# Sums of picked rows ahead of token tile 1's query, in pairs of picks, with row buffers released pick by pick

## The diff under test

The eight projections of token tile 1's query move from ahead of the first `weigh` to behind the first eight, one behind each, and their copies on ScalarE likewise; the two groups of late scores follow behind the ninth and tenth `weigh`. Picks are summed in pairs where they were summed in fours (the last eight singly, as before). `rows_used` now counts single picks, and GpSimd waits for the one pick that last used the buffer. The first 36 picks go round the first 12 buffers; the two buffers on the query weights join at pick 36 and wait for head 3 of tile 1, where they joined at pick 12 and waited for head 7. The diagonal matrices keep their eight places; ScalarE rewrites a place once the four picks that had that half of them have been summed.

```diff
+        EARLY = len(FREE_ROWS + ROWS_OF_XO)
+        FIRST_ROUNDS = 3 * EARLY
+        def row_of(j):
+            return j % EARLY if j < FIRST_ROUNDS else (j - FIRST_ROUNDS + EARLY) % NROWS
+        ROUND, LAST_USE, last_of, times = [], [], {}, {}
+        for j in range(TT * PH * TOPK):
+            s = row_of(j)
+            times[s] = times.get(s, 0) + 1
+            ROUND.append(times[s])
+            LAST_USE.append(last_of.get(s))
+            last_of[s] = j
-        SPREADS = [(j, QUAD) for j in range(0, LAST_QUAD, QUAD)] + [(j, 1) for j in range(LAST_QUAD, TT * PICKS_OF)]
+        SPREADS = [(j, 2) for j in range(0, LAST_QUAD, 2)] + [(j, 1) for j in range(LAST_QUAD, TT * PICKS_OF)]
...
             turn_rows(1)
-            for head in range(PH):
-                project_head(head, 1)
...
-                                              rhs=picked_rows[j % NROWS][:, D + 512 * c:D + 512 * c + 512],
+                                              rhs=picked_rows[row_of(j)][:, D + 512 * c:D + 512 * c + 512],
...
-                mm.then_inc(S("rows_used"), 1)
+                    mm.then_inc(S("rows_used"), 1)
...
                 weigh(k)
-                if k < 2:
-                    late_scores(k)
+                if k < PH:
+                    project_head(k, 1)
+                elif k < PH + 2:
+                    late_scores(k - PH)
...
             take_rows(1)
-            for head in range(PH):
-                read_pq(head, 1)
...
-                    act.wait_ge(S("rows_used"), min(k - 1, first // QUAD - 1))
+                    act.wait_ge(S("rows_used"), QUAD * (first // QUAD - 1))
...
-                if QUAD * (k + 2) in FIRST_PICK[1:-1]:
-                    exp_gates(FIRST_PICK.index(QUAD * (k + 2)))
+                ahead = SPREADS[k][0] + 2 * QUAD
+                if ahead in FIRST_PICK[1:-1]:
+                    exp_gates(FIRST_PICK.index(ahead))
                 spread_weights(k)
-                if k < 2:
-                    copy_scores(k)
-                if k == FIRST_OUT + 1:
+                if 1 <= k < PH + 1:
+                    read_pq(k - 1, 1)
+                elif PH + 1 <= k < PH + 3:
+                    copy_scores(k - PH - 1)
+                if SPREADS[k][0] == QUAD * (FIRST_OUT + 1):
                     square_final(0)
...
-                dve.wait_ge(S(f"rows_in_{j % NROWS}"), 16 * (j // NROWS + 1))
+                dve.wait_ge(S(f"rows_in_{row_of(j)}"), 16 * ROUND[j])
...
-                if j == len(FREE_ROWS + ROWS_OF_XO):
-                    pool.wait_ge(S("pq_done"), PH * TT)
-                if j >= NROWS:
-                    pool.wait_ge(S("rows_used"), (j - NROWS) // QUAD + 1)
+                if j == FIRST_ROUNDS:
+                    pool.wait_ge(S("pq_done"), PH + 4)
+                if LAST_USE[j] is not None:
+                    pool.wait_ge(S("rows_used"), LAST_USE[j] + 1)
```

More of the change, by code:

```diff
@@ L2084, in _ @@
             for k in range(len(SPREADS)):
-                if QUAD * (k + 2) in FIRST_PICK[1:-1]:
-                    exp_gates(FIRST_PICK.index(QUAD * (k + 2)))
+                ahead = SPREADS[k][0] + 2 * QUAD
+                if ahead in FIRST_PICK[1:-1]:
+                    exp_gates(FIRST_PICK.index(ahead))
                 spread_weights(k)
-                if k < 2:
-                    copy_scores(k)
-                if k == FIRST_OUT + 1:
+                if 1 <= k < PH + 1:
[3 more added lines that the diff above has]
+                if SPREADS[k][0] == QUAD * (FIRST_OUT + 1):
                     square_final(0)
-                if k == FIRST_OUT + 3:
+                if SPREADS[k][0] == QUAD * (FIRST_OUT + 3):
                     store(0)
@@ L2644, in dot @@
             def dot(j):
-                dve.wait_ge(S(f"rows_in_{j % NROWS}"), 16 * (j // NROWS + 1))
-                row = picked_rows[j % NROWS][:, 0:D]
+                dve.wait_ge(S(f"rows_in_{row_of(j)}"), 16 * ROUND[j])
+                row = picked_rows[row_of(j)][:, 0:D]
                 nc.vector.scalar_tensor_tensor(out=row, in0=row, scalar=1.0, in1=xg[:, j // PICKS_OF, :], op0=ALU.mult, op1=ALU.mult,
@@ L2650, in add_picked @@
             def add_picked(t):
-                dve.wait_ge(S("rows_used"), QUADS // TT * (t + 1))
+                dve.wait_ge(S("rows_used"), PICKS_OF * (t + 1))
                 for c in range(2):
@@ L2686, in _ @@
             for c, summed in enumerate((S("first_half_summed"), S("rows_used"))):
-                dve.wait_ge(summed, (TT, len(SPREADS))[c])
+                dve.wait_ge(summed, (TT, TT * PICKS_OF)[c])
                 cols = slice(512 * c, 512 * c + 512)
@@ L2766, in _ @@
                     pool.wait_ge(S("tile_done"), tile_no["xo", 1, 1] + 1)
-                if j == len(FREE_ROWS + ROWS_OF_XO):
-                    pool.wait_ge(S("pq_done"), PH * TT)
-                if j >= NROWS:
-                    pool.wait_ge(S("rows_used"), (j - NROWS) // QUAD + 1)
-                nc.gpsimd.indirect_dma_start(out=picked_rows[j % NROWS], out_offset=None, in_=w["peer_rows"],
+                if j == FIRST_ROUNDS:
+                    pool.wait_ge(S("pq_done"), PH + 4)
+                if LAST_USE[j] is not None:
+                    pool.wait_ge(S("rows_used"), LAST_USE[j] + 1)
+                nc.gpsimd.indirect_dma_start(out=picked_rows[row_of(j)], out_offset=None, in_=w["peer_rows"],
                                              in_offset=bass.IndirectOffsetOnAxis(ap=pick_rows[:, j:j + 1], axis=0)).then_inc(
-                                                 S(f"rows_in_{j % NROWS}"), 16)
+                                                 S(f"rows_in_{row_of(j)}"), 16)
         @block.sync
```

## The program it belongs to

```python
def peer_ffn(hn, wq, subkeys, down, up):
    q = (xt @ wq).reshape(N, H, 2, PEER_DKEY // 2)
    s = jnp.einsum('nhpd,hpkd->nhpk', q, subkeys)
    s_half, i_half = lax.top_k(s, K)                       # K = 16, H = 8
    ...                                                    # 16 best sums of pairs: eidx, top_s
    gate = jax.nn.softmax(top_s, axis=-1)
    def chunk(args):                                       # 128 tokens at a time
        xc, ec, gc = args
        act = jax.nn.gelu(jnp.einsum('cd,chkd->chk', xc, down[ec])) * gc
        return jnp.einsum('chk,chkd->cd', act, up[ec])
```

## Where the time went without the edit

| what | before |
|---|---|
| median of 3 runs | 1742.04 us |
| the profiled execution's own time | 1740.99 us |
| its span in the trace | 1739.0 us |
| mean granted TensorE clock | 0.916 |
| busy: PE, DVE, ACT, POOL | 81%, 42%, 26%, 18% of the span |
| DMA | 552.54 MB, mean 318 GB/s |
| of it the indirect DMAs (queue q0) | 268.45 MB, 37.3% of 16 engines' span |
| chain that ended last, largest parts | PE 42%, DMA 35%, DVE 13% |

### Profiler output for the unedited kernel

The page is one execution under the profiler, slowest core; times in us unless marked ns, Lnnn a source line. Parts: engine busy times, 40 slices in busy tenths (PEclk is TensorE's granted clock), DMA queues, the critical chain, the costliest instruction groups (busy, mean ns, idle before and its releaser), DMA issues.

```text
span 1739.0 us, 17695 instructions
## 1 busy us (share of the span) xinstructions
PE 1412.0 (81%) x6721; PEld 821.1 (47%) x6721; DVE 734.5 (42%) x1639; ACT 460.0 (26%) x1192; POOL 319.5 (18%) x295
## 2 busy tenths in 40 slices
PE   6999997675775767889999998687777788787787
PEld 5988663332332332447985767333333333333333
DVE  4663241000000000123754417377677675848444
ACT  4454021011100101232644321322322323232323
POOL 3000010000000000001000003254444444444442
PEclk9999989888887887999999999898999989988989
DMA  9534349999999999953412306789999999999996
GB/s 341 197 140 155 112 177 422 421 421 422 421 422 422 421 421 421 420 204 128 161 26 98 132 1 260 272 354 422 421 421 422 421 421 421 422 421 421 413 422 272
DMA packets 84276, 552.54 MB, mean 318 GB/s; under 512 B 13085, under 2 KB 15826, under 8 KB 18398
## 3 DMA queue, kind: packets, MB, share of 16 engines
q1 hardware_dynamic: 36432, 263.57, 37.5%
q0 software_dynamic: 36864, 268.45, 37.3%
q10 hardware_dynamic: 10894, 19.37, 3.2%
HBM read 550.29 MB, written 1.06 MB: 317 GB/s over the span
## 4 chain that ended last, share of the span: by engine, by line
PE 42%; DMA 35%; DVE 13%; ACT 4%; issue 2%; POOL 1%; SPq 1%; PEldq 0%; PEld 0%; DVEq 0%; ACTq 0%
DMA arena<-in_w_dram 22%; DMA arena<-in_peer_rows_dram,small 13%; PE bank L866 11%; PE bank L1605 10%; DVE arena L2647 5%; PE bank L1093 4%; PE bank L732 4%; PE bank L1177 2%; PE bank L1011 2%; PE bank L1553 1%; ACT arena L2060 1%; POOL arena L2771 1%; SPq L2808 1%; PE bank L1533 1%; PE bank L544 1%
## 5 line engine op out<-in xcount | busy, mean ns | idle before, releaser
L1605 PE MATMUL bank<-arena 128*128 128x512 f32 x1024 | 506.8, 655 | 134.0 <-ACT arena L2060 134.0
L1605 PEld LDWEIGHTS bank<-arena 128*128 128x128 f32 x1024 | 209.6, 209 | 429.3 <-issue 257.8
L2771 POOL DMA_INDIRECT arena<-in_peer_rows_dram,small x256 | 293.3, 1146 | 607.3 <-PE bank L1605 282.7
L2647 DVE SCALAR_TENSOR_TENSOR arena<-arena 128x1024 f32<-128x1024 f32 x256 | 312.8, 1225 | 210.5 <-DMA arena<-in_peer_rows_dram,small 207.9
L1093 PE MATMUL bank<-arena 128*32 128x512 f32 x1536 | 229.0, 750 | 139.6 <-DMA arena<-in_w_dram 138.0
L1093 PEld LDWEIGHTS bank<-arena 128*32 128x32 f32 x1536 | 63.3, 133 | 276.7 <-issue 274.7
L2261 DVE TENSOR_TENSOR arena<-arena,bank 128x512 f32<-128x512 f32 x8 | 5.5, 688 | 303.9 <-PE bank L1112 303.9
L2052 ACT ACTIVATE small<-small 128x4 f32<-128x4 f32 (+1 forms) x70 | 14.3, 205 | 431.2 <-DVE arena L2647 431.1
L2757 POOL MEMSET arena<- 128x1536 f32 x3 | 4.0, 1376 | 551.9 <-PE bank L732 551.9
L826 DVE TENSOR_TENSOR slot_lo<-arena,w_in_hi 128x2048 fp32r<-128x2048 f32 x28 | 63.9, 2290 | 51.4 <-ACT w_in_hi L798 51.0
L2060 ACT ACTIVATE arena<-ident,small 128x128 f32<-128x128 f32 x256 | 82.5, 390 | 2.6 <-PE bank L1605 0.3
(11 more groups left out here) (422 smaller groups left out, 1658.8 us busy)
## 6 DMA issues: line engine op xcount, KB each, us to landing
arena<-in_w_dram SPq DMA_DIRECT2D x192, 1024.0 KB, 21.2
arena<-in_packed_first_dram SPq DMA_DIRECT2D x28, 1024.0 KB, 7.4
arena<-in_packed_later_dram SPq DMA_DIRECT2D x28, 1024.0 KB, 8.0
arena<-in_mem_w_dram ACTq DMA_DIRECT2D x8, 1024.0 KB, 9.7
arena<-in_peer_rows_dram,small POOLq DMA_INDIRECT x256, 15.9
arena<-in_packed_later_dram SPq DMA_DIRECT2D x2, 816.0 KB, 13.2
arena<-in_packed_later_dram SPq DMA_DIRECT2D x2, 768.0 KB, 10.0
h<-in_x_dram ACTq DMA_DIRECT2D x1, 1024.0 KB, 5.2
```

The lines of the kernel that those rows point to most:

```text
L1605: mm = nc.tensor.matmul(bank[4 + 2 * t + c][:, :], lhsT=diag_w[:, j // QUAD % 2, j % QUAD, :], rhs=picked_rows[j % NROWS][:, D + 512 * c:D ...
L2647: nc.vector.scalar_tensor_tensor(out=row, in0=row, scalar=1.0, in1=xg[:, j // PICKS_OF, :], op0=ALU.mult, op1=ALU.mult, accum_out=dots[:, ...
L2771: nc.gpsimd.indirect_dma_start(out=picked_rows[j % NROWS], out_offset=None, in_=w["peer_rows"], in_offset=bass.IndirectOffsetOnAxis(ap=pic ...
```

## Expected

The prediction took the DMA engines to bound the pick stage from about 1140 us on. Won 22 us of unused transfer time, charged 5 us: 1742 - 22 + 5 = 1725 us, range 1719 to 1736.

## On the chip

New time over old: 0.9865, so faster.

| what | before | after |
|---|---|---|
| median, same job | 1741.82 us (4 runs, 1740.82 to 1745.32) | 1718.44 us (4 runs, 1717.39 to 1721.35) |
| ratio | | 0.9865, 95% interval 0.9847 to 0.9883 |
| the profiled execution's own time, and its span | 1740.99, 1739.0 us | 1721.35, 1719.3 us |
| mean granted TensorE clock | 0.916 | 0.943 |
| first pick issued, last dot begins | 1057.2, 1728.2 us | 1059.0, 1709.0 us |

The account below looks back on a forecast made before the run.

Parts of the forecast that it names:

- What bounds the stage: Pick stage from about 1140 us on: bound by the DMA engines at 421 GB/s, 2.49 us per pick, a rate the change leaves alone.
- What can be won, 22 us: Between 1080 and 1140 us only 266 of 421 GB/s flowed, so 22 us of transfer time went unused and can be won.
- When the first sum starts: Start of the pick stage on TensorE: first pair summed at about 1076 us, where the first sum started at 1094.1.
- The 5 us charged for slow rounds and for a wait at pick 32: Rounds of 6.2 us against 5.0 of transfer, and pick 32's row numbers ready only at 1138 to 1140 us: 5 us lost.
- The rival, ScalarE's copies making the rounds serial (1758 us): Query copies between pairs' weights make rounds about 10 us; sixteen picks summed at 1156, not 1140; about 1758 us; slower given 0.06.

## Afterwards

### Why the prediction was right in its mechanism and wrong in one term

The cause of the measured 23.4 us: with the change, GpSimd gets row buffers back before the DMA engines have run dry. Between 1080 and 1140 us they moved 266 GB/s before and 420 after, out of the 421 that they sustain, which is 22 us of transfer time, and the stage from the first issued pick to the last dot went from 671.0 to 650.0 us.

**What bounds the stage: right.** The forecast said that the picks' transfers bound everything from 1140 us on and that the change leaves their rate alone. From 1240 to 1690 us it was 421 GB/s in all seven kernels, whether TensorE's granted clock there was 0.91 or 0.98. The Trainium skill, in DMA: Bandwidth & Descriptors, section "Anatomy of one DMA — SWDGE (gpsimd) path", fits a DMA issued by GpSimd with 2.0 us plus its bytes at 436 GB/s. By that figure a 1.05 MB pick would take an estimated 2.4 us of transfer; the trace's 421 GB/s make it 2.49, and the measurement decides.

**What can be won, 22 us: right.** It was worked out from the unused share of one window, and 21.0 us came back in the stage.

**When the first sum starts: right.** Forecast 1076 us; in the trace 1077.7, in a stage that began 1.8 us later.

**The 5 us charged for slow rounds and for a wait at pick 32: wrong; nothing was paid.** This is the term that failed, and without it the forecast would have been 1720, beside a measured 1718.4. It was a charge and not a sum, and both readings under it were too high.

- A round of one pair and one projection was taken as 6.2 us, with half of a sum of four picks (8.8 us) for the pair. That sum had begun after an idle stretch, and its first 4 us ran at a granted clock of 0.57 (the last column but two), the rest at 1.00:

```profile
1094.00:1098.00 4.00, 3.90 (x5) 1.65 (x6) 1.23 (x2) 0.05 (x1) 0.00 (x0) 0.57 0.93 360
1098.00:1103.00 5.00, 5.00 (x14) 2.04 (x14) 1.23 (x2) 0.00 (x0) 0.00 (x0) 1.00 0.05 21
```

  In the changed kernel TensorE ran almost without a break at a granted clock of 1.00, the upper of its two levels (2.4 GHz). A pair took 3.4 us and the round 5.2, against 5.0 us of transfers.
- The row numbers for pick 32 were put 33 us behind the dot of pick 16, as in the trace of before, and so at 1138 to 1140 us. Those 33.4 us held two waits of VectorE for picks 22 and 23, 1.84 and 0.81 us, and these picks had been issued late because of the hole that the change closes. In the changed kernel VectorE did not wait there and needed 30.8 us. The dots of the two picks, before and after:

```profile
1140.55 1.23 DVE L2647 SCALAR_TENSOR_TENSOR arena<-arena 128x1024 f32<-128x1024 f32 x1 [1.84 <-DMA arena<-in_peer_rows_dram,small]
1144.23 1.23 DVE L2647 SCALAR_TENSOR_TENSOR arena<-arena 128x1024 f32<-128x1024 f32 x1 [0.81 <-DMA arena<-in_peer_rows_dram,small]
...
1123.18 1.23 DVE L2662 SCALAR_TENSOR_TENSOR arena<-arena 128x1024 f32<-128x1024 f32 x1
1126.09 1.23 DVE L2662 SCALAR_TENSOR_TENSOR arena<-arena 128x1024 f32<-128x1024 f32 x1
```

  The row numbers were made at 1137.0, in a stage that began 1.8 us later, so 3 to 5 us earlier than forecast, and pick 32 was issued 78.7 us behind the first pick. The other end of the wait, the transfers up to pick 31 through at 1138 to 1140 us, was about right. With the row numbers held back by 10 us of added VectorE work, the transfers ran out about 83 us behind the first issue (forecast: 81 to 83), and from an issue to its first bytes passed nearly 2 us. By these figures pick 32 had to go out some 81 us behind the first pick, an estimate. GpSimd's wait of 8.3 us is real and lies beside the path. The same section of the Trainium skill says that the fixed part of a DMA's time is mostly completion, after the data has moved. The trace agrees that landings trail the bytes: in the run with the row numbers held back pick 31 landed at 1143.0 us (14.6 us behind its issue at 1128.4), and from 1142 on hardly a byte moved (2 GB/s). How much of that lag is completion no run here separates.

The charge was close to real, all the same. In that run pick 32 went out 11.3 us later than in the changed kernel and the stage grew by 9.0 us (10.4 and 9.7 against a second trace of the changed kernel), so the changed kernel has between 0.7 and 2.3 us of slack at this place.

**The rival, ScalarE's copies making the rounds serial (1758 us): did not happen.** ScalarE waited mostly 3.6 us for a projection and had the weights and diagonal matrices of a later pair ready 1.3 us after its copy, while TensorE was busy with the sum between; TensorE was busy for 59.8 of the 60 us.

**What the forecast did not see: the change holds two cures for the same hole.** Order and ring alone, with sums and release in fours, took 1722.1 us (before on that chip 1743.9), 21.8 us faster. Pairs and release pick by pick alone, on the old order and ring, took 1728.5, 15.4 us faster. Together they bring 23.4 to 23.6, not 37, since the hole has only 22 us. Pairs, release pick by pick and the new order with the old ring took 1729.8, no better than without the new order: pick 12 then waited 25.4 us for a buffer on the query weights. Release pick by pick alone took 1736.5 us against 1742.1, only 5.6 us. With sums of four the late scores, the gates' exponent and VectorE's dots stay in one chain, in which VectorE waited 15.6 us, against 7.0 with pairs.

The 23.4 us of the medians and the stage's 21.0 us come from different executions. In a second trace of the changed kernel the stage was 21.7 us shorter than before, its end 0.5 us shorter and its start 1.2 us earlier; the start moved by 3.0 us between the two traces of the changed kernel and is no gain of the change. What stays open is whether pairs bring more than the 2 us at the kernel's end once the order is new; it is not clear of the scatter of the runs.

### What to carry to other kernels

Where a later stage runs at the limit of the DMA engines, count the unused transfer time ahead of it: that is the ceiling, and two changes that both bring buffers back earlier share it rather than add up. Work that frees a buffer belongs ahead of work that nobody waits for yet, and a ring should take its next buffer by when that one comes free, not by its number. Before charging a wait, take out of the old stretch the waits that the change itself removes (here 2.65 of 33.4 us), and take a duration from a place where the engine was as busy as it will be. A wait of the issuing engine costs only what remains after the transfers already queued have run out.

### What the runs showed of the hardware

- The median time from issue to landing of a pick rose from 15.9 to 27.0 us, while the rate stayed at 421 GB/s. It followed the step of the groups and not the hole: 16.0 us with the new order and sums in fours, 27.0 with pairs on the old order. With pairs the rows are issued earlier and stand in the queue for longer; a longer time to landing was here a sign of a fuller queue, not of a slower one.
- TensorE's granted clock in the long stretch followed the size of the groups: 0.91 to 0.92 with sums in fours, 0.96 to 0.98 with pairs, whatever the order. Four picks took 8.83 us after an idle time of 4 us and 7.13 us after 0.7 us. The idle time alone does not decide it: the first pair, after 2.99 us of idle time both times, took 3.70 us in one trace of the changed kernel and 5.40 in the other. It moved nothing, as the transfers set the pace.
- The last picks land long after the summed rate has fallen. In the changed kernel the rate was 426 GB/s from 1698 to 1699 us and 57 from 1702 to 1703, yet VectorE's last dots still waited for their transfers, 2.5 us apart, until 1709.0 us. No run shows why.

```profile
1698.00:1699.00 1.00, 1.00 (x4) 0.27 (x2) 0.00 (x0) 0.80 (x3) 0.00 (x0) 1.00 1.02 426
1702.00:1703.00 1.00, 1.00 (x4) 0.32 (x2) 0.83 (x2) 0.14 (x1) 0.00 (x0) 1.00 0.14 57
```
